# Two output chunks interleaved after each recurrence and attention block, and recurrence chains placed on other weight units

## The edit

The output sums behind RG, HG and attention compute their first two chunks as a pair. The order of the 16 units is now: units 0 to 5 of chunk 0, units 0 to 5 of chunk 1, units 6 and 7 of chunk 0, units 6 and 7 of chunk 1. The last group's channels are so needed at the 13th unit, not at the seventh. The loads follow the same order, and VectorE adds chunk 0 to h before position 14. Hooks of the recurrences move to other units. In HG the log part is cut into hooks at 1, 3 and 4 (VectorE) and 1 and 2 (ScalarE); the multiplication of hs_rows by the gain leaves y_rows and gets a hook of its own at 19; the last group's levels stand two units apart, as in the looped groups.

```diff
-        def product(pe, fl, acts, units=UNITS, n=W, tiles=NT, by_channel=False, hooks=None, halves=False):
-            ps = out_ps[fl.c % 2]
-            pe.wait_ge(out_free, fl.chunk() + 1)
+        def product(pe, fl, acts, units=UNITS, n=W, tiles=NT, by_channel=False, hooks=None, halves=False, order=None):
+            order = order or [(0, j) for j in range(units)]
             last = UNIT_K * units - 1
-            for j in range(units):
-                if hooks and j in hooks:
-                    hooks[j]()
-                slot = fl.slot(j)
-                pe.wait_ge(low_ready, fl.unit(j) + 1 + RING)
+            for i, (c, j) in enumerate(order):
+                ps = out_ps[(fl.c + c) % 2]
+                if j == 0:
+                    pe.wait_ge(out_free, fl.chunk() + 1 + c)
+                if hooks and i in hooks:
+                    hooks[i]()
+                slot = fl.slot(i)
+                pe.wait_ge(low_ready, fl.unit(i) + 1 + RING)
...
+        PAIR_NEEDS_ALL = 12
+        PAIR = [(c, j) for js in ((0, 1, 2, 3, 4, 5), (6, 7)) for c in range(2) for j in js]
...
# RG, ScalarE and VectorE
-            recurrence = lambda g: {0: lambda: gates(g, 1), 1: lambda: rate_exp(g), 2: lambda: root(g),
-                                    5: lambda: y_high(g)}
+            recurrence = lambda g: {0: lambda: gates(g, 1), 2: lambda: rate_exp(g), 4: lambda: root(g),
+                                    7: lambda: y_high(g)}
-            recurrence = lambda g: {1: lambda: rates(g), 2: lambda: squares(g), 3: lambda: scan(g),
-                                    5: lambda: y_low(g)}
+            recurrence = lambda g: {1: lambda: rates(g), 3: lambda: squares(g), 5: lambda: scan(g),
+                                    7: lambda: y_low(g)}
...
# HG
-        LEVEL_AT = {False: tuple(range(5, 23, 2)), True: (2, 3, 5, 6, 8, 9, 11, 12, 14)}
-        SCORES_AFTER = {False: 2, True: 1}
-        TAIL_AT = {False: 23, True: 16}
+        LEVEL_AT = {False: tuple(range(5, 23, 2)), True: tuple(range(4, 22, 2))}
+        TAIL_AT = {False: 23, True: 22}
...
-                tail = {at_ + SCORES_AFTER[last]: lambda: outputs(g), at_ + (5 if last else 7): lambda: turn(g)}
+                tail = {at_ + (1 if last else 2): lambda: outputs(g), at_ + (5 if last else 7): lambda: turn(g)}
                 if last:
-                    tail[at_ + 6] = lambda: pe.wait_ge(hg["ylow"], g + 1)
+                    tail[2 * UNITS + PAIR_NEEDS_ALL] = lambda: pe.wait_ge(hg["ylow"], g + 1)
...
-                others = {0: lambda: f_out(g), 1: lambda: log_part(g), 8: lambda: v_out(g), 16: lambda: s_out(g),
-                          at_ + 2: lambda: out_squares(g), at_ + 3: lambda: out_root(g),
-                          at_ + (6 if last else 7): lambda: y_high(g)}
+                others = {0: lambda: f_out(g), 1: lambda: log_exp(g), 2: lambda: log_one(g), 8: lambda: v_out(g), 16: lambda: s_out(g),
+                          at_ + 2: lambda: (out_squares(g), out_root(g)), at_ + (5 if last else 7): lambda: y_high(g)}
                 if not last:
-                    others[24] = lambda: q_out(g, after=g)
+                    others[26] = lambda: q_out(g, after=g)
...
-                others = {1: lambda: log_part(g), at_: lambda: masked(g, NL - 1), at_ + 2: lambda: out_var(g),
-                          at_ + 3: lambda: y_rows(g), at_ + (6 if last else 7): lambda: y_low(g)}
+                others = {1: lambda: log_abs(g), 3: lambda: log_parts(g), 4: lambda: log_sums(g),
+                          19: lambda: gate_rows(g), at_: lambda: masked(g, NL - 1),
+                          at_ + 2: lambda: out_var(g), at_ + 3: lambda: y_rows(g),
+                          at_ + (5 if last else 7): lambda: y_low(g)}
...
# attention, TensorE (ScalarE and VectorE: y_high and y_low of the last group at 6 and 7, not both at 6)
-                    return {**tail, 5: lambda: turn_y(g, 0),
-                            6: lambda: (turn_y(g, 1), pe.wait_ge(at["ylow"], g * 2 + 2))}
+                    return {**tail, 6: lambda: turn_y(g, 0), 7: lambda: turn_y(g, 1),
+                            PAIR_NEEDS_ALL: lambda: pe.wait_ge(at["ylow"], g * 2 + 2)}
...
# the sums behind RG, HG and attention
+        def paired_pe(pe, fl, head):
+            product(pe, fl, y_parts, hooks=head, order=PAIR)
+            for c in range(2, CHUNKS):
+                product(pe, fl, y_parts)
+
+        def paired_dve(dve, fl, head, last=False):
+            first_done = PAIR_NEEDS_ALL + 2
+            splits(low, dve, fl, units=len(PAIR), chunks=2,
+                   hooks={**head, first_done: lambda: add_to_h(dve, fl, 0, last, units=first_done)})
+            for c in range(2, CHUNKS):
+                splits(low, dve, fl, last=last and c == CHUNKS - 1, hooks={0: lambda: add_to_h(dve, fl, c - 1, last)})
+            add_to_h(dve, fl, CHUNKS - 1, last)
```

More of the change, by code:

```diff
@@ L126, in chunk, with next @@
         return v
-    def next(self, units):
+    def next(self, units, chunks=1):
         self.u += units
-        self.c += 1
+        self.c += chunks
     @contextmanager
@@ L264, in by_half, with splits @@
             return w[:, slot].rearrange("p a (r f) -> p a r f", r=UNIT_K)[:, :, r, :]
-        def splits(part, eng, fl, units=UNITS, hooks=None, last=False, hold=0):
+        def splits(part, eng, fl, units=UNITS, hooks=None, last=False, hold=0, chunks=1):
             for j in range(units):
@@ L274, in splits @@
                         part(eng, fl, j + RING)
-            fl.next(units)
+            fl.next(units, chunks)
         def splits_held(part, eng, fl, hold):
@@ L315, in product @@
                 mm.then_inc(unit_used, 1)
-            fl.next(units)
+            fl.next(len(order), 1 + order[-1][0])
         def tokens_of(hi, lo):
@@ L684, in dve_attn_b, with add_to_h @@
             return step
-        def add_to_h(dve, fl, c, last=False, late=False):
-            chunk_done(dve, fl)
+        def add_to_h(dve, fl, c, last=False, late=False, units=None):
+            if units is None:
+                chunk_done(dve, fl)
+                ps = chunk_ps(fl)
+            else:
+                dve.wait_ge(unit_used, fl.unit(units) + RING)
+                ps = out_ps[fl.c % 2]
             hs = h[:, :, c * W:(c + 1) * W]
-            dve.tensor_tensor(hs, chunk_ps(fl)[:], hs, ALU.add).then_inc(out_free, 1)
+            dve.tensor_tensor(hs, ps[:], hs, ALU.add).then_inc(out_free, 1)
             if last:
@@ L1313, in program @@
                                           "parts", "scores", "masked", "o", "sq", "var", "root", "y", "turned",
-                                          "yhigh", "ylow")}
+                                          "yhigh", "ylow", "s")}
         h_ssq, h_var, h_root, h_scale = (small[:, 16 + 8 * i:24 + 8 * i] for i in range(4))
         NL = len(LEVELS) + 2
-        LEVEL_AT = {False: tuple(range(5, 23, 2)), True: (2, 3, 5, 6, 8, 9, 11, 12, 14)}
-        SCORES_AFTER = {False: 2, True: 1}
-        TAIL_AT = {False: 23, True: 16}
+        LEVEL_AT = {False: tuple(range(5, 23, 2)), True: tuple(range(4, 22, 2))}
+        TAIL_AT = {False: 23, True: 22}
         def hg_hooks(chunk, last, shift, level, others):
@@ L1335, in hg_hooks, with hg_pair @@
             return hooks
+        def hg_pair(hooks):
+            return {**hooks(2), **{UNITS + j: f for j, f in hooks(3).items()}}
         def hg_groups(eng, fl, first, group):
@@ L1381, in group @@
                 at_ = TAIL_AT[last]
-                tail = {at_ + SCORES_AFTER[last]: lambda: outputs(g), at_ + (5 if last else 7): lambda: turn(g)}
+                tail = {at_ + (1 if last else 2): lambda: outputs(g), at_ + (5 if last else 7): lambda: turn(g)}
                 if last:
-                    tail[at_ + 6] = lambda: pe.wait_ge(hg["ylow"], g + 1)
-                hooks = lambda chunk: hg_hooks(chunk, last, SCORES_AFTER[last], lambda l: scores(g, l), tail)
+                    tail[2 * UNITS + PAIR_NEEDS_ALL] = lambda: pe.wait_ge(hg["ylow"], g + 1)
+                hooks = lambda chunk: hg_hooks(chunk, last, 2, lambda l: scores(g, l), tail)
                 product(pe, fl, x_parts, hooks=hooks(0))
@@ L1388, in group @@
                 if last:
-                    return hooks(2)
+                    return hg_pair(hooks)
                 product(pe, fl, x_parts, by_channel=True, hooks=hooks(2))
@@ L1417, in s_out, with log_exp, log_one @@
                 act.activation(hs_rows, chunk_ps(fl)[:], ACT.Silu).then_inc(out_free, 1)
-            def log_part(g):
+                act.drain().then_inc(hg["s"], 1)
+            def log_exp(g):
                 act.wait_ge(hg["abs"], g + 1)
                 act.activation(flat(he), flat(he), ACT.Exp)
+            def log_one(g):
                 act.drain()
@@ L1475, in dve_hg, with log_abs @@
             dr()
-            def log_part(g):
+            def log_abs(g):
                 dve.wait_ge(hg["f"], g + 1)
@@ L1480, in log_part, with log_parts @@
```

(81 more changed lines are left out.)

## What the kernel has to compute

```python
for layer in range(2):
    if layer == 0:
        h = rms_norm_2(x, rec_norm)
        rg_x, rg_g, hg_q, hg_f, hg_i, hg_g = split(h @ rec_w_in)        # 6 x 2048 columns
        y_a = rg_lru(conv(rg_x), ...) * silu(rg_g)                      # 2048 channels
        o = hgrn2_chunkwise(q(hg_q), k(hg_f), hg_i, log_f(hg_f))        # 16 heads of 128
        y_b = rms_norm_2(o, hg_out_norm) * silu(hg_g)                   # 2048 channels
        y = concatenate([y_a, y_b]) @ rec_w_out                         # 4096 x 2048
    else:
        h = rms_norm_2(x, att_norm)
        q, k, v, g = split(h @ att_w_in)                                # 4 x 2048 columns
        o = rms_norm_2(diff_attention(rope(norm(q)), rope(norm(k)), v, lam), att_sub_norm)
        y = (o * silu(g)) @ att_w_out                                   # 2048 x 2048
    x = x + y
```

## Baseline

| | |
|---|---|
| median of 3 runs | 2550.79 us (2545.6 to 2551.21) |
| the profiled execution: its own time | 2547.83 us |
| its span | 2546.0 us |
| mean granted clock of TensorE | 0.974 |
| busy: TensorE, its weight loads, VectorE, ScalarE | 94%, 82%, 68%, 56% |
| chain that ended last: TensorE, VectorE, ScalarE | 83%, 5%, 4% |
| memory read | 502.55 MB, 198 GB/s |

### Profiler output for the unedited kernel

The page is one execution under the profiler, slowest core; times in us unless marked ns, Lnnn a source line. Parts: engine busy times, 40 slices in busy tenths (PEclk is TensorE's granted clock), DMA queues, the critical chain, the costliest instruction groups (busy, mean ns, idle before and its releaser), DMA issues.

```text
span 2546.0 us, 40076 instructions
## 1 busy us (share of the span) xinstructions
PE 2385.8 (94%) x13278; PEld 2081.2 (82%) x13278; DVE 1721.7 (68%) x2265; ACT 1430.0 (56%) x1747; POOL 15.8 (1%) x26
## 2 busy tenths in 40 slices
PE   6999896999999999979998999999978989999999
PEld 6989786887878888759997898898967778888877
DVE  4565555988889898565667448686765456666654
ACT  4444344877778687645655345545543355565553
POOL 1000000000000000000000000000000000000000
PEclk9999898999999999989999999999988999999999
DMA  5544454999999898644545654444433545555555
GB/s 173 157 134 149 132 166 147 374 325 341 356 316 378 300 373 295 195 147 150 165 158 175 187 183 145 145 150 155 141 116 97 177 154 177 178 170 178 176 155 165
DMA packets 278458, 506.48 MB, mean 199 GB/s; under 512 B 30929, under 2 KB 37345, under 8 KB 277825
## 3 DMA queue, kind: packets, MB, share of 16 engines
q1 hardware_dynamic: 276960, 499.66, 59.8%
q0 software_dynamic: 1376, 5.24, 0.7%
HBM read 502.55 MB, written 2.10 MB: 198 GB/s over the span
## 4 chain that ended last, share of the span: by engine, by line
PE 83%; DVE 5%; ACT 4%; DVEq 2%; issue 2%; DMA 1%; ACTq 1%; SPq 1%; POOL 0%
PE out_ps L313 73%; PE mix L1360 2%; ACT w_hi L255 2%; DVE w_lo L260 2%; PE mix L934 2%; PE mix L435 1%; PE mix L544 1%; DVEq L1544 0%; PE mix L966 0%; PE out_ps L2041 0%; DMA raw<-rec_w_in 0%; DVEq L1505 0%; DVE x_lo L422 0%; DVE work L1268 0%; PE mix L553 0%
## 5 line engine op out<-in xcount | busy, mean ns | idle before, releaser
L260 DVE TENSOR_TENSOR w_lo<-raw,w_hi 128x1024 fp32r<-128x1024 f32 x756 | 918.1, 1224 | 647.6 <-ACT w_hi L255 627.4
L255 ACT ACTIVATE w_hi<-raw 128x1024 fp32r<-128x1024 f32 x756 | 799.6, 1061 | 824.5 <-PE out_ps L313 787.4
L313 PE MATMUL out_ps<-w_hi,x_hi 128*128 128x512 f32 x1728 | 688.2, 398 | 10.7 <-DVE w_lo L260 9.1
L313 PE MATMUL out_ps<-w_hi,x_lo 128*128 128x512 f32 x1728 | 675.9, 391 | 0.0
L313 PE MATMUL out_ps<-w_lo,x_hi 128*128 128x512 f32 x1728 | 675.5, 391 | 0.0
L313 PE MATMUL out_ps<-x_hi,w_hi 128*128 128x256 f32 x1408 | 405.8, 288 | 12.8 <-DVE w_lo L260 10.7
L313 PE MATMUL out_ps<-x_lo,w_hi 128*128 128x256 f32 x1408 | 400.5, 284 | 0.0
L313 PE MATMUL out_ps<-x_hi,w_lo 128*128 128x256 f32 x1408 | 400.4, 284 | 0.0
L313 PEld LDWEIGHTS out_ps<-w_hi,x_hi 128*128 128x128 f32 x1728 | 326.7, 189 | 76.2 <-DVE w_lo L260 10.3
L313 PEld LDWEIGHTS out_ps<-w_hi,x_lo 128*128 128x128 f32 x1728 | 325.9, 189 | 69.4
L313 PEld LDWEIGHTS out_ps<-w_lo,x_hi 128*128 128x128 f32 x1728 | 326.7, 189 | 64.1
(11 more groups left out here) (367 smaller groups left out, 1928.0 us busy)
## 6 DMA issues: line engine op xcount, KB each, us to landing
raw<-rec_w_in SPq DMA_DIRECT2D x384, 256.0 KB, 2.9
raw<-att_w_in SPq DMA_DIRECT2D x256, 256.0 KB, 2.8
raw<-w_in SPq DMA_DIRECT2D x128, 256.0 KB, 2.9
raw<-w_gate SPq DMA_DIRECT2D x128, 256.0 KB, 4.4
raw<-w_up SPq DMA_DIRECT2D x128, 256.0 KB, 5.0
work<-w_gate SPq DMA_DIRECT2D x128, 256.0 KB, 4.1
work<-w_up SPq DMA_DIRECT2D x128, 256.0 KB, 4.8
raw<-w_down SPq DMA_DIRECT2D x128, 256.0 KB, 4.5
```

Source lines behind the costliest of these rows:

```text
L255: act.activation(w_hi[:, slot], raw_at(rslot), ACT.Copy).then_inc(high_ready, 1)
L260: dve.tensor_tensor(w_lo[:, slot], raw_at(fl.raw_slot(j)), w_hi[:, slot], ALU.subtract).then_inc(low_ready, 1)
L313: mm = pe.matmul(o, lhs, rhs, start=first and q == 0, stop=k == last and q == 2, skip_group_check=by_channel)
```

## Timing with the edit

| | before | after |
|---|---|---|
| median, us | 2551.0 (2545.6 to 2557.07, 4 runs) | 2473.01 (2472.87 to 2475.08, 4 runs) |
| the profiled execution: its own time, its span | 2547.83, 2546.0 | 2475.08, 2473.3 |
| mean granted clock | 0.974 | 0.983 |
| busy: TensorE, VectorE, ScalarE | 94%, 68%, 56% | 96%, 70%, 58% |

What follows compares the result with a forecast made beforehand. TensorE was taken as the limit, all gains on its path: 31 (last gated group) + 7 (looped gated groups) + 13 (RG) + 4 (attention) = 55 us, giving 2496 us, between 2484 and 2514 us.

Steps and rivals of the forecast that it cites:

- The kernel is bound by TensorE there: Where the change acts: TensorE's product runs back to back; a blocked recurrence chain delays the next unit and TensorE waits.
- Last HG group, 31 us of 37 lost: Last gated group's 22 units before the last channels: 118 us for 81 us of work; 31 us counted back.
- Looped HG groups, 7 us: Looped gated groups: w_lo waits of about 3 us in each of three; splitting the log part gives about 7 us.
- RG, 8 us for the last y_lo and 5 us for w_lo: RG recurrence: six more units (16 us) cover the y_lo tail; with the w_lo waits, 8 + 5 = 13 us back.
- Attention, 4 us: Attention: 78 us with 73.6 us busy; 4 us counted back.
- Added work is nil: The pair interleaves two accumulators; the first chunk's add has two units (5.5 us) to free its bank.
- The strongest way to a slower kernel: Later hooks block ScalarE, starving seven groups by 6 us each; with late banks, near 2562 us; slower by over 0.3%: 0.02.
- the late banks: Part of the slower case: banks freed late at each pair, helping it end near 2562 us; no size of its own.

## Looking back

### Why the kernel became faster, and by more than forecast

The main cause: TensorE bounds this part of the kernel, and it no longer waits for chains that ran inside the splitting of its weights. In the stretch from the second RG group to the last matmul its idle time fell by 52.1 us and, since it then kept its full clock, the same matmuls took 22.7 us less. Together that is 74.8 us, beside the 78 us measured between the medians (2551.0 to 2473.01 us, ratio 0.9696, interval 0.9673 to 0.9718).

Which parts did it is known from single undoings. With the last gated (HG) group's hooks put back, 1.5 units apart, the kernel took 2504.1 us, 31 us more; with the RG hooks packed again 2491.2 us, 18 us more; with the log part back in one hook 2483.6 us, 10.6 us more. The pair of chunks without any moved hook took 15 us off (2547.45 to 2532.73 us). By itself it is the smaller part, but the last group's wider spacing needs the six extra units that it brings (this follows from the order of the hooks; no run had the spacing without the pair). The undoings of the last group and of RG and the pair's share there add up to the gains: 30.3 + 6.9 of 37.0 us, 15.9 + 5.7 of 21.7 us.

Point by point, as the prediction had it:

- The kernel is bound by TensorE there, and recurrence chains, served from inside the splitting, make it wait: right. VectorE in the log hook left the weight units for 9.4 us, 2.9 of them waiting for ScalarE, and TensorE then stood still for 3.03 us for want of w_lo.
- Last HG group, 31 us of 37 lost: the stretch gained 37.0 us, so the 6 us that were left out, without a reason given, came back too. Its levels, two units apart, keep the step that was forecast, 7.24 us: the chain after has scores at 1862.93, 1870.17 and 1877.41 us. Here the lower clock was in the sum, as it lay inside the measured window: 24.0 us of the gain are idle time (27.6 to 3.6 us) and 12.9 us busy time (163.5 to 150.6 us).
- Looped HG groups, 7 us: 9.8 us, 8.3 of idle time and 1.5 of clock. The split log part is nearly all of it, since joining it again cost 8.8 us in these groups. The waits for w_lo alone had been 9.1 us, priced at 7.
- RG, 8 us for the last y_lo and 5 us for w_lo, 13 us together: this is the term that was furthest off. From the second RG group to the end of the sum the kernel gained 21.7 us. The idle part is 15.4 us, the recorded waits of 8.4 us and three times 2.3 us (7.0 us, priced at 5). The other 6.3 us are clock, priced at nothing: the three RG groups that run under another's recurrence lost 2.6 to 4.1 us each (56.31, 57.76 and 57.81 us against 53.72) and not 2.3. The forecast had the pair's six more units cover this tail; by themselves they did not. With the wait for y_lo lifted by the pair alone, w_lo held TensorE up for 3.1 us one unit later, a wait that had been hidden behind it; the pair gave RG 5.7 us, and the spread hooks, which also removed the hidden wait, the rest.
- Attention, 4 us: 6.4 us. The recorded waits are 4.4 us (77.84 - 73.43), and the window behind them, with a clock of 0.98, had another 1.8 us (72.62 us for 26 units that take 2.72 us at full clock). The pair alone gave 5.0 us; it left a wait of 1.2 us ahead of the last transposes, which is gone in the kernel after, where they stand one unit later.
- Added work is nil, and the first chunk's add frees its bank in time: right. TensorE has no wait for a bank in the pair, and the sum behind RG with two HG chunks is 133.40 us with 133.40 us busy.
- The strongest way to a slower kernel, ScalarE blocked at the later hooks and starving every group by 6 us: it did not happen. In the second block of the kernel after TensorE waits for no w_lo at all. Its figure, 2562 us, could not be followed either: seven groups of 6 us are 42 us, less than the forecast gain of 55, and the late banks had no price.

So the failed step is the price of a wait. The mechanism was right, but outside the last HG group a wait was counted at its own length or less, and the slower matmuls behind it at nothing; and in the last group 6 of its 37 us were left out. Put in on purpose, eight waits of together 34.3 us made the kernel 45.5 us slower, with 11.3 us in matmuls that ran slower behind six of them; the clock stood at half for 3 to 6 us behind each of the six. In the kernel before it can be seen behind the wait of 8.36 us for y_lo: 128x512 matmuls start 0.43 us apart, against 0.23 us at full clock (12 in 2.75 us).

```profile
1400.00 0.63 PE L313 MATMUL out_ps<-w_lo,y_hi 128*128 128x512 f32 x1
1400.43 0.63 PE L313 MATMUL out_ps<-w_hi,y_lo 128*128 128x512 f32 x1
1400.86 0.63 PE L313 MATMUL out_ps<-w_hi,y_hi 128*128 128x512 f32 x1
```

The granted clock there is 0.50 in the four microseconds from 1399.41 us on, the lower of two levels, 1.2 and 2.4 GHz. The Trainium skill, "TensorE: Matmul & The Clock Gate", Part 1, says that a clock gate passes the array's clock at one of these two levels, by how busy TensorE has lately been; the trace agrees, with 427 ns between 128x512 matmuls at the low level.

In numbers, the stretch gained 74.8 us, 20 us more than forecast. Some 10 us of that are the clock outside the last HG group (22.7 - 12.9), counted at nothing; 4 us are waits outside it that came back (28.1 us of idle time) but were priced lower (24 us); 6 us are what was left out in the last group. That the idle time alone, 52.1 us, comes near the 55 us forecast is luck, since the forecast held clock too, in the last group's term. What stays open: not every wait did this. In the kernel before, the first RG group's wait of 2.3 us left the clock at 1.00 and the same wait in the next two groups lowered it to 0.97 over the group; two of the three waits of about 3 us in the looped HG groups left it at 1.00. What spared these was not tried.

### What to carry to other kernels

Where one engine bounds the time and others feed it through a short ring, no hook of a feeder should take longer than the units that stand ready when it starts, and no hook should wait for another engine's answer: put the waiting step one or two units later. Count what stands ready, not the size of the ring: four units are 10.9 us of TensorE's work (4 x 2.73), but when the hook of 9.4 us started TensorE had 7.6 us of it left. To price TensorE's waits, compare whole stretches of equal work, or read the clock and the busy time behind each wait as well as its length; the list of waits shows only the idle part. And a wait that ends last hides those before it, so look for the next one before counting it as won.

### What the runs showed of the hardware

A wait of 2.39 us, put in on purpose, was followed by 4 us at a clock of 0.58, and one of 9.12 us was followed by fewer slow matmuls than one of 2.73 us: in both 18 matmuls ran in the first 4 us behind it, where full clock gives 33 or 34, but in the next 4 us 34 ran behind the long wait and only 27 behind the short one. Over the six inserted waits from 2.39 to 9.12 us the slow matmuls cost 1.9 us a wait. By these figures four waits of 2.4 us cost some 17 us and a single one of 9.1 us some 11 us. That is an estimate, and the first figure an upper one, since some such waits, as two of the three in the looped HG groups of the kernel before, left the clock alone.
